# Turning the normed rows for cross attention and feed-forward on the DMA crossbar instead of TensorE, in chunks 1 to 6

## The diff under test

For the rows x and f of chunks 1 to 6 (48 tiles of 128 rows) the sync engine issues a transposing DMA from UB into UTB, and VectorE then multiplies UTB in place by the norm weights, in 8 instructions of 128x128 each instead of one of 128x1024 out of PSUM. `qx` and `gu` wait for the last of these. Chunks 0 and 7 stay on TensorE. For the 48 tiles the stages stand in another order, and the planner counts no TensorE time for a turn and less VectorE time for a gain, so its interleaving comes out anew.

```diff
+def crossed(kind, c):
+    return kind in ("x", "f") and 0 < c < 7
+
 def out_stages(add, i, c, kind):
     for tt in range(4):
...
                 if tt > 1 and (hf, q) == (1, 1):
                     add(0.0, "unit", kind, c, tt - 2)
+                    if crossed(kind, c):
+                        add(0.0, "turn", kind, c, tt - 2)
+                if tt == 3 and (hf, q) == (1, 2) and crossed(kind, c):
+                    add(0.0, "gain", kind, c, 0)
+    if crossed(kind, c):
+        add(1.0, "sq", kind, c, 2)
+        add(1.0, "post", i, c, 3)
+        add(1.5, "unit", kind, c, 2)
+        add(1.0, "turn", kind, c, 2)
+        add(0.5, "sq", kind, c, 3)
+        add(1.5, "gain", kind, c, 1)
+        add(1.0, "unit", kind, c, 3)
+        add(2.5, "turn", kind, c, 3)
+        add(2.5, "gain", kind, c, 2)
+        add(2.0, "gain", kind, c, 3)
+        return
...
-    elif s == "turn" and a[0] != "ox" and not (a[0] == "a" and a[1] > 1):
+    elif s == "turn" and a[0] != "ox" and not (a[0] == "a" and a[1] > 1) and not crossed(*a[:2]):
         pe = 0.23 if a[0] == "ya" else 0.45
     elif s == "gain":
-        dve = 0.68 if a[0] == "ya" else 1.2
+        dve = 0.68 if a[0] == "ya" or crossed(*a[:2]) else 1.2
...
         def pe_qx(c, ct, q):
-            pe.wait_ge(*ev.at("bank_read", "turn", "x", c, 3))
+            pe.wait_ge(*ev.at("gained", "x", c, 3))
...
         def pe_gu(c, ct, half, q):
-            pe.wait_ge(*ev.at("bank_read", "turn", "f", c, 3))
+            pe.wait_ge(*ev.at("gained", "f", c, 3))
...
+        def sp_turn_row(kind, c, tt):
+            sp.wait_ge(*ev.at("unit", kind, c, tt))
+            if kind == "f":
+                sp.wait_ge(*ev.at("mm", "out", 1, c, tt, 1, 3))
+            elif tt == 0:
+                sp.wait_ge(*ev.at("res", 2, c - 1, 3, 1))
+            sp.dma_start_transpose(out=UTB[:, :, tt * 128:(tt + 1) * 128], in_=UB.of(kind, c, tt)[:, :]).then_inc(*ev.up("row_tile%d" % tt, "turned", kind, c, tt, by=16))
...
         def dve_gain(kind, c, tt):
...
+            if crossed(kind, c):
+                dve.wait_ge(*ev.at("turned", *t))
+                for k in range(8):
+                    u = UTB[:, k, tt * 128:(tt + 1) * 128]
+                    ins = dve.tensor_scalar(u, u, gcols[:, (8 if kind == "x" else 16) + k:(9 if kind == "x" else 17) + k], None, ALU.mult)
+                ins.then_inc(*ev.up("dve_gain", "gained", *t))
+                return
```

More of the change, by code:

```diff
@@ L950, in tensor_program @@
             for stage, *a in order:
-                if stage == "turn" and a[0] != "ox" and (a[0] != "a" or a[1] < 2):
+                if stage == "turn" and a[0] != "ox" and (a[0] != "a" or a[1] < 2) and not crossed(*a[:2]):
                     pe_turn(*a)
@@ L1436, in sync_program @@
                     sp_turn_ox(*a[1:])
+                if stage == "turn" and crossed(*a[:2]):
+                    sp_turn_row(*a)
                 if stage == "turn" and a[0] == "a" and a[1] > 1:
@@ L1506, in dve_gain @@
                               gcols[:, gofs:gofs + nk].unsqueeze(2).broadcast_to([128, nk, 128]), ALU.mult).then_inc(*ev.up("dve_gain", "bank_read", "turn", *t))
-            if kind == "a":
+            if kind in ("a", "x", "f"):
                 ev.also("dve_gain", "gained", *t)
```

## The computation

```python
def rmsnorm(x, g):
    xf = x.astype(jnp.float32)
    y = xf * lax.rsqrt(jnp.mean(xf * xf, axis=-1, keepdims=True) + EPS)
    return (y * g.astype(jnp.float32)).astype(x.dtype)

# D_MODEL 1024, SEQ 4096, MEM_LEN 256, X_HEADS 4 of 256, D_FF 2816
u = rmsnorm(h, norm_mix_pre)
proj = u @ w_in                       # gates, conv input, q, k, v of three branches
...                                   # short convolution; sparse attention (compressed, selected, window)
mixed = jnp.concatenate([rmsnorm(y_conv, norm_conv_out), rmsnorm(y_att, norm_attn_out)], axis=-1)
h = h + rmsnorm(mixed @ w_out, norm_mix_post)

hn = rmsnorm(h, norm_x_pre)           # rows "x" below
mn = rmsnorm(mem, norm_mem)
qx = (hn @ w_q_x).reshape(b, s, X_HEADS, X_HEAD_DIM)
...
h = h + rmsnorm(ox @ w_o_x, norm_x_post)

hn = rmsnorm(h, norm_ffn_pre)         # rows "f" below
g, up = jnp.split(hn @ w_gate_up, 2, axis=-1)
h = h + rmsnorm((jax.nn.silu(g) * up) @ w_down, norm_ffn_post)
```

## Where the time went without the edit

| | before |
|---|---|
| three runs, median (lowest to highest) | 2714.27 us (2707.97 to 2780.2) |
| profiled execution | 2712.78 us, span 2711.7 us |
| TensorE matmul busy (PE) | 2377.1 us, 88% |
| VectorE busy (DVE) | 1418.4 us, 52% |
| ScalarE busy (ACT) | 1421.5 us, 52% |
| PE's share of the chain that ended last | 69% (DVE 14%, DMA 5%) |
| mean granted TensorE clock of the cores | 0.948 to 0.954 |

### Its profile

How to read it: one execution, slowest core, us unless ns; L and a number is a source line. 1 busy time by engine, 2 the same in 40 slices (tenths; PEclk the granted TensorE clock), 3 DMA queues, 4 the chain that set the end, 5 groups by cost and what they waited for, 6 DMA issues and landing times.

```text
span 2711.7 us, 46822 instructions; the slowest of 8 cores (2698.3 to 2711.7 us)
## 1 busy us (share of the span) xinstructions
PE 2377.1 (88%) x17202; PEld 1231.1 (45%) x17202; DVE 1418.4 (52%) x3261; ACT 1421.5 (52%) x3020; POOL 539.3 (20%) x1419
## 2 busy tenths in 40 slices
PE   4768888978999889998999899998899988998697
PEld 2343434444544445444544445544455444553343
DVE  5646644576455664646556544556433664224532
ACT  2442644256625664367724678356785267765311
POOL 3231422052102320032201320023101041002100
PEclk8878989988999989999999999998999989999899
DMA  9967588964353545435453434535334342224343
GB/s 156 240 150 198 126 193 187 251 187 105 112 182 102 178 104 167 129 106 152 126 172 109 149 98 141 171 108 160 98 102 124 120 148 86 94 97 146 116 134 122
DMA packets 183381, 382.79 MB, mean 141 GB/s; under 512 B 88432, under 2 KB 95600, under 8 KB 183152
## 3 DMA queue, kind: packets, MB, share of 16 engines
q1 hardware_dynamic: 155472, 286.86, 34.8%
q0 software_dynamic: 12560, 37.87, 9.0%
q10 hardware_dynamic: 15120, 55.06, 6.5%
HBM read 346.94 MB, written 48.76 MB: 146 GB/s over the span
## 4 chain that ended last, share of the span: by engine, by line
PE 69%; DVE 14%; DMA 5%; issue 4%; ACT 4%; POOL 3%; SPq 0%; DVEq 0%; ACTq 0%; POOLq 0%
PE psb L151 41%; PE pss L151 16%; PE pso L151 11%; DVE TH L127 3%; ACT P L159 2%; DMA UT<-UA 2%; DVE OXA L123 1%; DVE RT L119 1%; ACT junk L159 1%; POOL RS L119 1%; DMA UTBF<-OXA 1%; DVE H L119 1%; DVE UTBF L119 1%; PE psb L155 1%; POOL SUMS L119 1%
## 5 line engine op out<-in xcount | busy, mean ns | idle before, releaser
L159 ACT ACTIVATE P<-pss 128x512 bf16<-128x512 f32 (+1 forms) x1728 | 877.3, 530 | 445.5 <-PE pss L151 410.8
L151 PE MATMUL psb<-UTBF,WB 128*128 128x512 bf16 (+1 forms) x3392 | 894.3, 382 | 10.9 <-DVE UTBF L119 7.3
L151 PE MATMUL pss<-QS,KE 128*128 128x512 bf16 (+3 forms) x1152 | 426.8, 375 | 52.4 <-ACT P L159 49.9
L151 PEld LDWEIGHTS psb<-UTBF,WB 128*128 128x128 bf16 x3392 | 311.0, 99 | 283.1 <-issue 14.5
L135 POOL TENSOR_SCALAR_AFFINE_SELECT P<-P 128x128 bf16<-128x128 bf16 x736 | 228.1, 317 | 858.3 <-ACT P L159 846.0
L151 PEld LDWEIGHTS pso<-VV,P 128*128 128x128 bf16 x4224 | 277.9, 100 | 238.0 <-POOL P L135 21.3
L151 PE MATMUL psb<-WB,AT 128*128 128x512 bf16 x1408 | 375.1, 382 | 5.4 <-DVE UTBF L115 3.9
L151 PE MATMUL pso<-VV,P 128*128 128x65 bf16 x4224 | 321.3, 196 | 20.1 <-POOL P L135 15.3
L127 DVE SCALAR_TENSOR_TENSOR TH<-TH,psb 128x512 f32<-128x512 f32 x176 | 120.6, 685 | 263.9 <-ACT TH L159 263.0
L159 ACT ACTIVATE TH<-psb 128x512 f32<-128x512 f32 x176 | 105.0, 597 | 185.1 <-PE psb L151 179.4
L127 DVE SCALAR_TENSOR_TENSOR AT<-psb,TH 128x512 bf16<-128x512 f32 x176 | 121.3, 689 | 144.4 <-PE psb L151 142.9
(11 more groups left out here) (227 smaller groups left out, 2875.5 us busy)
## 6 DMA issues: line engine op xcount, KB each, us to landing
WB<-keep_b SPq DMA_DIRECT2D x322, 512.0 KB, 3.6
WA<-keep_a ACTq DMA_DIRECT2D x105, 512.0 KB, 4.8
WB<-wb POOLq DMA_DIRECT2D x46, 512.0 KB, 8.2
keep_b<-WB SPq DMA_DIRECT2D x46, 512.0 KB, 9.2
H<-x SPq DMA_DIRECT2D x32, 512.0 KB, 6.8
out<-FO SPq DMA_DIRECT2D x32, 512.0 KB, 5.2
XT<-x SPq DMA_DIRECT2D x28, 512.0 KB, 4.7
gpost<-gpost SPq DMA_DIRECT2D x24, 512.0 KB, 6.8
```

The lines of the kernel that those rows point to most:

```text
L151: return self.carry(self.eng.matmul(*a, **k))
L159: return self.carry(self.eng.activation(**k))
```

## Forecast, written ahead of the run

TensorE was taken to bound the kernel, busy for 88% of the span with 69% of the chain. The terms -22 -19 +30 +3 summed to -8 us, so 2706 us, likeliest 2704, range 2672 to 2740.

## On the chip

The kernel now needs 2.5% more time.

The change made the kernel slower: 2776.1, 2779.0 and 2789.8 us against 2714.3 us (median), a ratio of 1.025 with a 95% interval of 1.021 to 1.029, some 68 us.

The account below looks back on a forecast made before the run.

Parts of the forecast that it names:

- the balance of the waits at the junctions: Between output projection and qx or gu: 19 us of TensorE waiting for UB goes, 30 us of exposed longer way comes.
- 48 turns off TensorE give back 22 us: On TensorE, the bounding engine: each turn costs the chain 0.45 us, so removing 48 of 66 gives back 22 us.
- 19 us of waiting for UB go, as 48/66 of 26.5: TensorE's 26.5 us idle before the 528 transposes, nearly all for UB: 48/66 of it, 19 us, no longer occurs.
- Each junction becomes 3 to 5 us longer, 2.5 us of it exposed, 30 us in all: Last UB to first qx or gu, 12 junctions: 3 to 5 us longer; attention work hides part, 30 us stays exposed.
- VectorE stands still for the DMA for about 125 us: VectorE, in order, waits for transposing DMAs: 62.6 us over 24 like tiles, so about 125 over 48; TensorE loses 0 to 5.
- 0.2 us more a tile: VectorE's gains as eight small multiplications: 1.41 us a tile against one gain of 1.22 us, 9 us more in all.
- The way named as the strongest to a slower kernel: Half of VectorE's 125 us stall reaches TensorE through late evictions and softmax denominators: about 2765 us; no chance of its own.

## Review

### Why the prediction was wrong

The forecast was 2704 us, a little faster, with slower by over 2% at 8 in 100; measured were some 2779 us. **The main cause of the measured outcome is the longer way from the normed rows to the next product: a junction, from the last matmul of an output projection to the first of qx or gu, takes 19.0 us on average and took 15.0, twelve times, 47.6 of the 58.6 us that the cores lost on average, and TensorE stands idle for 44.4 us more in them (102.8 in place of 58.4).** Inside a junction, between the last UB and the first product, the way grew from 4.6 to 8.4 us. Three measured parts stand behind the loss:

- The crossbar itself. With the interleaving of before kept and only the turns and gains changed, the kernel took 2753.6 us (one run) against 2713.4.
- About half of that is a collision that the diff sets up: four weight loads of 512 KB go out on the same queue right ahead of the third turn, which then lands in 6.5 us, not 3.3. Issuing these loads behind the fourth turn, with nothing else changed, took the kernel from some 2779 to 2755 us. The third turn's first packet moves 3.2 us after its issue, the second turn's 1.2 us after. The Trainium skill, "DMA: Bandwidth & Descriptors", section "Queues, rings and completion order", says that on each DMA engine the descriptors of an issuing queue are consumed in ring order. By that a turn issued behind 2 MB of weights waits for them, and the trace agrees with its late first packets.
- The new interleaving. With the new plan and all turns on TensorE the kernel was 0.67% slower than before (0.43 to 0.92%), 18 us. Part of it lies in the output projections, which took 7.7 us more. Why the plan is worse wasn't tried; the costs it was given don't match what was measured: it counts 0.68 us of VectorE for a gain that keeps it busy for 67.7/48 = 1.41 us.

The step that failed is the balance of the waits at the junctions. The forecast took 19 us of waiting away and put 30 us back, 11 us more in all; measured were 44.4 us more idle time of TensorE in the junctions, 41.9 with the interleaving of before kept. Two further costs stood at nothing in it, the new interleaving and the clock. Point by point:

- *48 turns off TensorE give back 22 us.* Too much, though the smaller miss. The moved turns had kept TensorE busy for 34.7 us, but with the interleaving of before kept its matmul time in the junctions fell by 13.2 us only, and the time outside the junctions and their neighbourhood by 4.0. The end of a junction is set by the rows arriving: TensorE's idle time in the junctions rose from 58.4 to 100.3 us at the same time, so taking work off it didn't shorten them.
- *19 us of waiting for UB go, as 48/66 of 26.5.* Wrong. In the kernel before, the 384 transposes that were moved had 4.9 us idle before them, and the others, those of the first and last chunk and of the memory, had 21.6. A share by count was taken of a wait that is spread unevenly.
- *Each junction becomes 3 to 5 us longer, 2.5 us of it exposed, 30 us in all.* The 4.0 us measured lie in that range, but they were the full loss to the wall clock, 47.6 us, and in part for another reason: with the old interleaving the junctions grew by 28.7 us, and 18.9 came with the new plan, which puts more attention matmuls into them. The exposed waiting itself was too small at 2.5 us a junction: TensorE's idle time grew by 3.5 us in each with the old interleaving and by 3.7 in the change. By the planner's own costs 4.1 us of attention matmuls stand behind the last UB of a junction, to cover a way of 8.4 us; in the kernel before it was 2.9 us for 4.6.
- *VectorE stands still for the DMA for about 125 us.* Too large: 29.0 us; most of it stands before the gain of the third tile (23.8 us in the mean of the cores), as the first two turns of four land before VectorE gets to their gains. *0.2 us more a tile*: right, 1.41 against 1.22 us. The way named as the strongest to a slower kernel, this stall passing to the attention work and the evictions, isn't what happened: the waits of the qx and gu products for VectorE's evictions into AT, the gated products of the feed-forward, grew from 3.0 to 7.1 us only. It passed on through the gains themselves, for whose last one TensorE waited 30.6 us.
- The clock was left out. TensorE idles longer in the junctions and its granted clock falls: 0.59 in one of them against 0.77, and 0.81 against 1.00 in the stretch behind it. Time at 1.2 GHz rose from 268.5 to 375.2 us. The Trainium skill, "TensorE: Matmul & The Clock Gate", section "What's actually happening", says that "the default state is throttled, and activity releases the throttle"; the granted clocks above agree. The first 48 matmuls behind the junctions took 7.7 us more than before, 11.0 with the old interleaving. With matmuls whose result is overwritten placed in the waits, the time at the half clock fell to 290.7 us and these 48 took 9.0 us less, but the junctions grew by 6.1 us, and the kernel stayed at about 2774 us. What the low clock costs inside the junctions stays open.

What else stays open: the 21 us between the kernel with the loads moved and the one with all turns on TensorE in the same interleaving (2742.1 and 2720.7 us, mean of the cores). Of these 9.7 lie in the junctions, 5.7 in the 48 matmuls behind, 4.2 in the projections and 1.9 outside. The 3.1 us of a landing, where a turn took 0.45 us, and gains that queue on VectorE may account for them, but they weren't taken apart. The crossbar and the new plan, each alone, cost 36.2 and 15.5 us in the mean of the cores, the two together 58.6; where the other 6.9 come from wasn't tried either.

### What to carry to other kernels

Work that an engine does in a stretch whose end another wait sets is worth little when it is taken away: ask first which wait ends last in that stretch, and what the change does to that chain, from the last producer to the first consumer. Before a transfer is put on a critical path, look at what its queue issues just ahead of it at that point of the program: the median landing of a like transfer elsewhere says little, and moving the bulk loads behind it gave back about half the cost here. When a planner is given new costs, measure its new order with the old mechanism as well, as the order has a price of its own.

### What was not expected of the hardware

- The same transposing DMA of 128x1024 landed in 3.1 us with nothing else in flight and in 6.5 us on average behind four loads of 512 KB, at worst in 9.6 us on the profiled core and in 11.2 on another.
- Time at the half clock isn't a loss of half that time: of 375 us of it TensorE was busy in 255 us. Where it was busy throughout, in the products behind the junctions, 18.8 us less of it shortened them by 9.0 us.
- Eight multiplications of 128x128 in place keep VectorE busy for 1.41 us, more than the 1.22 us of one of 128x1024 out of PSUM; having the operand in SBUF bought nothing here.
